# C times h of the short convolution in SBUF, group norm matmuls one slot later, sums of squares from slot 34, two buffers for the sample's C

## What was changed

The product C times h goes back into `p_c` in SBUF, where ScalarE's first tap, the history and VectorE's taps read it, and no longer into the PSUM bank of h. A bank of h is then free after that product ("shm") and no longer after the last tap ("shu"), and `p_c` waits for the last tap. `pick` counts 1.5 us for a bank of h. In odd slots the product goes ahead of the other channel group's tap. The sample's C takes turns between two buffers. The group norm steps "g" and "n" come a slot later (two slots where the sample rides along), but for chunk 3. The 8 sums of squares for the next norm, on slots 25, 27, ... 39 behind c0 before, are on slots 34 to 41, and their closing steps on d0 + 5 and d0 + 6. The sequence steps of the sample are spread over 20 slots, before over 22.

```diff
@@ -56,7 +56,7 @@
 
 
 GROUP_US = {512: 1.73, 128: 0.45}
-HELD_US = dict(sc=1.0, sh=3.5, sb=1.5, gs=1.0, os=1.5, gd=1.0, od=1.5, wo=1.5)
+HELD_US = dict(sc=1.0, sh=1.5, sb=1.5, gs=1.0, os=1.5, gd=1.0, od=1.5, wo=1.5)
 
 
 def cast_group(b):
@@ -215,8 +215,7 @@
 
         b = min(range(4), key=lambda i: self.held[i])
         self.clock = max(self.clock, self.held[b]) + GROUP_US[NT[q]]
-        late = GROUP_US[512] * 2 if kind == "sh" and cc == 0 and q != SMP else 0.0
-        self.held[b] = self.clock + late + (1.5 if q == SMP else HELD_US[kind])
+        self.held[b] = self.clock + (1.5 if q == SMP else HELD_US[kind])
         return b
 
     def gated(self, l, k, half, gate, out, wg, wo, tl):
@@ -297,7 +296,8 @@
             for step, o in STEP.items():
                 if ci == SMP and step in ("g", "n"):
                     continue
-                self.put(min(c0 + (base + o) * u, d0 + 1), step, c)
+                late = 1 if step in ("g", "n") and ci != 3 else 0
+                self.put(min(c0 + (base + o + late) * u, d0 + 1), step, c)
         if k == 0:
             self.put(c0, "csxs", l)
             self.put(d0, "csss", l)
@@ -309,9 +309,9 @@
             self.put(d0, "ssmp", l)
         nid = (1, k + 1) if k < 3 else (2, 2)
         for j, it in enumerate(self.sums(l, *nid, "pool")):
-            self.put(c0 + (25 + 2 * j) * u, *it)
-        self.put(d0 + 2 * v, "st", (l,) + nid, 5)
-        self.put(d0 + 3 * v, "rs", (l,) + nid, 5)
+            self.put(c0 + (34 + j) * u, *it)
+        self.put(d0 + 5, "st", (l,) + nid, 5)
+        self.put(d0 + 6, "rs", (l,) + nid, 5)
         for j, it in enumerate(self.applies(l, *nid)):
             self.put(d0 + (14 + j if k < 3 else 8 + 2 * j), *it)
         if k < 3:
@@ -321,7 +321,7 @@
                     self.put(b0 + 3 if (k, j) != (0, 1) else d0, "lda", l, b)
                 elif j < 5:
                     self.put(d0 + 1, "lda", l, b)
-                o = d0 + 2 + 22 * j // n
+                o = d0 + 2 + 20 * j // n
                 if j == 2 and n > 5:
                     self.put(o + 3, "lda", l, b + 3)
                 self.put(o - 2, "qa", l, b)
@@ -871,7 +871,7 @@
             smp = k == SMP
             wait_w(s["wn"])
             X = EXT[l]
-            free = dict(x=("sx" if smp else "tap", i), z=("zs", i), sc=("scc", i), sh=("shm" if smp else "shu", i), sb=("sb", i), gs=("gt", i),
+            free = dict(x=("sx" if smp else "tap", i), z=("zs", i), sc=("scc", i), sh=("shm", i), sb=("sb", i), gs=("gt", i),
                         gd=("gt", i), os=("m1", i), od=("od", i), wo=("res", (l, 1, k, m)))[kind]
             bank(s["bank"], *free)
             out = pb(s["bank"], NT[k])
@@ -1198,12 +1198,12 @@
             l, k, m, i = s["l"], s["k"], s["m"], s["i"]
             ac.wait_ge("psc", i)
             if k == SMP:
-                if m > 0:
-                    ac.wait_ge("shm", AT["sh", l, k, m - 1])
-                ac.acopy(s_tmp[0][:], pb(s["bank"], 128), "scc", i)
+                if m > 1:
+                    ac.wait_ge("shm", AT["sh", l, k, m - 2])
+                ac.acopy(s_tmp[m % 2][:], pb(s["bank"], 128), "scc", i)
             else:
                 if m >= 2:
-                    ac.wait_ge("shm", AT["sh", l, k, m - 2])
+                    ac.wait_ge("shu", AT["sh", l, k, m - 2])
                 elif k > 0:
                     ac.wait_ge("mm", (l, k - 1, 7))
                 else:
@@ -1231,8 +1231,8 @@
             elif m == 0 and l == 1:
                 ac.wait_ge("ssp", 0)
             ac.wait_ge("shm", i)
-            ac.act(p_u[m % 2][:], pb(s["bank"]), AF.Identity, scale=w(2))
-            ac.acopy(hist_s[:, m, :], pb(s["bank"], 2, 510), "shh", i)
+            ac.act(p_u[m % 2][:], p_c[m % 2][:], AF.Identity, scale=w(2))
+            ac.acopy(hist_s[:, m, :], p_c[m % 2][:, 510:512], "shh", i)
 
         def gate(s):
             l, k, i = s["l"], s["k"], s["i"]
@@ -1541,11 +1541,11 @@
                     ve.wait_ge("ast", (l, 0))
                 ve.wait_ge("scc", AT["sc", l, k, m])
                 ve.wait_ge("psh", i)
-                ve.tt(pv[:, :, 2:10], seq3(s_tmp[0][:]), seq3(ps), ALU.mult, "shm", i)
+                ve.tt(pv[:, :, 2:10], seq3(s_tmp[m % 2][:]), seq3(ps), ALU.mult, "shm", i)
                 return
             ve.wait_ge("scc", AT["sc", l, k, m])
             ve.wait_ge("psh", i)
-            ve.tt(ps, p_c[m % 2][:], ps, ALU.mult, "shm", i)
+            ve.tt(p_c[m % 2][:], p_c[m % 2][:], ps, ALU.mult, "shm", i)
 
         def short_tap(l, k, m, d):
             i = AT["sh", l, k, m]
@@ -1560,7 +1560,7 @@
             ub = p_u[m % 2]
             ve.wait_ge(*(("shh", i) if d == 1 else ("su1", i)))
             last = d == 2 and k == 0
-            ve.stt(ub[:, d:512], pb(S[i]["bank"], 512 - d), w, ub[:, d:512], ALU.mult, ALU.add, "su1" if d == 1 else ("shu" if last else "su2"), i)
+            ve.stt(ub[:, d:512], p_c[m % 2][:, 0:512 - d], w, ub[:, d:512], ALU.mult, ALU.add, "su1" if d == 1 else ("shu" if last else "su2"), i)
 
         def short_carry(l, k, m):
             i = AT["sh", l, k, m]
@@ -1698,10 +1698,9 @@
                     carried_s(s["l"], s["k"])
             elif kind == "sh":
                 l, k, m = s["l"], s["k"], s["m"]
+                short_m(s)
                 if m % 2:
                     short_tap(l, k, m - 1, 1)
-                short_m(s)
-                if m % 2:
                     short_tap(l, k, m - 1, 2)
                     short_carry(l, k, m - 1)
             elif kind == "sb":
```

## The program it belongs to

```python
h = modulate(rmsnorm(x, norm_mix), sh2, sc2)
proj = h @ w_in
z, xbc, dt_raw, sc_b, sc_c, sc_h, gate_ssd, gate_sc = _split(proj, ...)
# Mamba-2 SSD branch
xbc_c, new_buf_xbc = causal_dwconv(xbc, buf_xbc, ssd_conv_w)
...
y, s_new = ssd_scan(xh, dt, a, bs, cs, s_ssm)          # in chunks of 128 tokens
y = group_rmsnorm(y * jax.nn.silu(z), ssd_norm, SSD_GROUPS)
y_ssd = y @ w_out_ssd
# short gated convolution branch: W_out(B * conv3(C * h))
u, new_buf_sc = causal_dwconv(sc_c * sc_h, buf_sc, sc_conv_w)
y_sc = (sc_b * u) @ w_out_sc
# gated merge, one output projection
merged = jax.nn.sigmoid(gate_ssd) * y_ssd + jax.nn.sigmoid(gate_sc) * y_sc
x = x + g2[:, None, :] * (merged @ w_o)
```

## The kernel as it stood

| | before |
|---|---|
| time, median of 3 | 3715.05 us |
| profiled execution, its own time | 3718.67 us |
| its span, slowest core (cores 3699.2 to 3717.1) | 3717.1 us |
| TensorE (PE) busy | 3510.1 us, 94% |
| VectorE (DVE) busy | 1723.1 us, 46% |
| ScalarE (ACT) busy | 1497.6 us, 40% |
| GpSimd (POOL) busy | 815.3 us, 22% |
| granted clock of TensorE, mean of the cores | 0.988 to 0.991 |
| 840 to 910 us (tile 1, layer 0): PE, DVE, ACT busy of 70 us | 64.73, 57.66, 43.20 us |
| one GpSimd add of 128x512 f32 (E from t_ac and Rb) | 1058 ns |
| share of PE in the chain of work that ended last | 75% |

### Its profile

One profiled execution on the slowest core, in us unless ns is written; L12 is line 12 of the kernel. 1 busy time (PEld: TensorE's weight loads), 2 busy tenths in 40 slices (PEclk: granted clock), 3 DMA queues, 4 the chain that ended last, 5 costly groups with the idle time before them and its releaser, 6 DMA issues.

```text
span 3717.1 us, 59776 instructions; the slowest of 8 cores (3699.2 to 3717.1 us)
## 1 busy us (share of the span) xinstructions
PE 3510.1 (94%) x22207; PEld 1763.8 (47%) x22207; DVE 1723.1 (46%) x3530; ACT 1497.6 (40%) x2638; POOL 815.3 (22%) x996
## 2 busy tenths in 40 slices
PE   4999999889999998999999999999999999899998
PEld 2554445544444444554445544455444444455443
DVE  3332227657575843323223222376666676432333
ACT  4221216646565653313213112266565656331232
POOL 1110102424334340101101101024252535100000
PEclk9999999999999999999999999999999999999999
DMA  8899876596866545787846768444858554455363
GB/s 154 148 140 155 128 121 173 156 255 193 221 199 190 159 120 120 131 125 125 130 86 121 124 129 138 94 140 133 266 170 246 173 184 140 119 90 91 48 131 84
DMA packets 139493, 543.83 MB, mean 146 GB/s; under 512 B 17712, under 2 KB 19408, under 8 KB 137168
## 3 DMA queue, kind: packets, MB, share of 16 engines
q0 software_dynamic: 54560, 230.81, 38.6%
q1 hardware_dynamic: 84656, 309.20, 25.5%
HBM read 717.43 MB, written 91.05 MB: 218 GB/s over the span
## 4 chain that ended last, share of the span: by engine, by line
PE 75%; DVE 8%; ACT 6%; DMA 6%; issue 4%; POOL 1%; DVEq 0%; SPq 0%; POOLq 0%; ACTq 0%
PE psum L506 75%; DMA ws<-ffn_w_gu 3%; DVE n_tmp L494 1%; ACT L503 1%; DMA ws<-wscr 1%; ACT E L503 1%; ACT n_tmp L503 1%; ACT Rb L503 1%; DVE E L494 1%; ACT psum L503 1%; DVE xdt L485 1%; DVE vT L485 1%; DVE x L494 0%; DVE psum L485 0%; DVE sT L485 0%
## 5 line engine op out<-in xcount | busy, mean ns | idle before, releaser
L506 PE MATMUL psum<-P,ws 128*128 128x512 bf16 x5120 | 1160.8, 383 | 55.8 <-DMA ws<-ffn_w_gu 17.0
L506 PE MATMUL psum<-Q,ws 128*128 128x512 bf16 x5120 | 1146.6, 381 | 33.4 <-DVE vT L485 11.2
L506 PEld LDWEIGHTS psum<-P,ws 128*128 128x128 bf16 x5120 | 494.6, 99 | 640.6 <-issue 97.9
L506 PEld LDWEIGHTS psum<-Q,ws 128*128 128x128 bf16 x5120 | 493.3, 98 | 608.1 <-issue 53.7
L485 DVE TENSOR_TENSOR hid<-f_sg,psum 128x512 bf16<-128x512 f32 (+1 forms) x440 | 267.4, 608 | 910.7 <-PE psum L506 865.9
L506 PE MATMUL psum<-hid,wdq 128*128 128x512 bf16 (+1 forms) x3520 | 650.4, 347 | 0.5 <-DMA wdq<-ffn_w_down 0.5
L503 ACT ACTIVATE f_sg<-psum 128x512 f32<-128x512 f32 (+1 forms) x440 | 233.4, 531 | 820.3 <-PE psum L506 819.9
L506 PEld LDWEIGHTS psum<-hid,wdq 128*128 128x128 bf16 x3520 | 314.2, 98 | 331.4 <-issue 1.2
L494 DVE SCALAR_TENSOR_TENSOR x<-psum,modT,x 128x512 f32<-128x512 f32 x192 | 144.0, 750 | 487.9 <-PE psum L506 487.8
L518 POOL DMA_DIRECT2D ws<-ffn_w_gu x176 | 93.9, 538 | 613.4 <-PE psum L506 608.1
L503 ACT ACT_TABLE_LOAD x130 | 166.8, 1283 | 135.9 <-DVE xS L485 75.4
(11 more groups left out here) (211 smaller groups left out, 3482.4 us busy)
## 6 DMA issues: line engine op xcount, KB each, us to landing
ws<-wscr SPq DMA_DIRECT2D x336, 512.0 KB, 4.6
ws<-ffn_w_gu POOLq DMA_DIRECT2D x176, 512.0 KB, 9.2
wdq<-ffn_w_down POOLq DMA_DIRECT2D x64, 704.0 KB, 8.2
ws<-w_ada POOLq DMA_DIRECT2D x72, 512.0 KB, 7.7
Rb<-ascr SPq DMA_DIRECT2D x64, 512.0 KB, 5.2
wscr<-w_in POOLq DMA_DIRECT2D x50, 512.0 KB, 13.1
xscr<-x SPq DMA_DIRECT2D x32, 512.0 KB, 8.6
x<-xscr SPq DMA_DIRECT2D x32, 512.0 KB, 10.3
```

What stands on the lines that cost most here:

```text
L506: self.put(self.e.matmul(out, lhsT=lhsT, rhs=rhs, start=start, stop=stop), name, key)
```

## Forecast, written ahead of the run

TensorE, busy 94%, was taken to set the time, with only about 207 us idle to win. Savings of 14, 6, 8 and 5 us made 33; less a third, 22 us, giving 3693 us, range 3677 to 3708.

## Measured

Change in run time: +1.4%.

| | before | after |
|---|---|---|
| time, median of 4 | 3718.14 us | 3771.46 us |
| ratio to before | | 1.0135, interval 1.0119 to 1.0152 |
| span of the profiled execution, slowest core | 3717.1 us | 3771.0 us |
| PE busy | 3510.1 us | 3531.2 us |
| PE not busy (span less busy) | 207.0 us | 239.8 us |

The kernel is 1.35% slower, about 50 us. Of the 53.9 us between the two spans, 32.8 us are more idle time of TensorE and 21.1 us are matmuls that took longer. VectorE, with the same 3530 instructions, is 33.0 us busier. In some executions, whatever the kernel, the cores of one die run at a lower granted clock and take longer; ratios are of executions without this, and where every execution of a run had it, times of the other die's cores are given.

The account below looks back on a forecast made before the run.

Parts of the forecast that it names:

- The instructions that read SBUF in place of PSUM I cost as equal: Costing of VectorE and ScalarE instructions that read the product from SBUF: no added time against reading PSUM.
- VectorE's lateness sets TensorE's waits in this stage: In the mixer TensorE waits for banks VectorE has not read out; VectorE is busy 57.66 of 70 us.
- Banks that come free earlier: In the mixer, four banks rotate, giving a bank of B about three groups to come free: 14 of 19.4 us for vT.
- The norm steps a slot later: Group norm's matmuls wait for xd, 10.0 us in all; a slot is longer than most of these waits: 8 us saved.
- For the sample 11 us were counted: Sample's waits: second buffer removes 6 of 6.6 us for s_tmp, and 5 of 13.4 us go for p_sg and vTs.
- The way to slower that was named: Packed sums of squares come late among GpSimd's adds, holding TensorE some 3 us in each of 8 tiles: 24 us, 3724 us.
- One third was to be given back: Of 33 us gained, a third returns because a TensorE that waits less runs into VectorE or a weight load elsewhere.

## Afterwards

### Why the prediction was wrong

It forecast 22 us less, 3693 us in a range of 3677 to 3708, and 0.06 for slower. Measured: 3771.46 us against 3718.14, ratio 1.0135 (interval 1.0119 to 1.0152).

The main cause is one operand. With the product C times h in SBUF, each later tap of the short convolution (a scalar_tensor_tensor of VectorE) has both tensor inputs in SBUF, and it and GpSimd's instructions that read SBUF hold each other up. The taps rose from 744 to 904 ns in the mean, the longest from 751 to 1641 ns. Moving the product to SBUF and nothing else, with the old order of the banks, gave 1.0134 (1.0111 to 1.0158), as much as the whole change; with GpSimd's reading operations turned into memsets the same move gave 0.9965 against 0.9976 with the product in PSUM. The Trainium skill, "SBUF — State Buffer", section "Who interferes with whom", states this as a rule: "A DVE instruction with two SBUF inputs contends with a GpSimd instruction that reads SBUF, not with one that only writes it". The runs agree on both halves, the second by the tap of 0.75 us beside a memset.

Point by point:

- "The instructions that read SBUF in place of PSUM I cost as equal." This is the step that failed. Alone they are about equal (749 against 743 ns in the median); beside GpSimd's reads they are not, and the profile before had GpSimd busy 25.13 us of the 70 from 840 to 910 us, where VectorE was busy 57.66. The price was 20.5 us more in the taps and 33.0 us more VectorE time over all. The trace of before had a sign of it: an add of two columns with both inputs in SBUF took up to 536 ns, with a median of 160; with GpSimd's reads turned into memsets none took more than 164.
- That VectorE's lateness sets TensorE's waits in this stage was right, and it turned against the change: the added time reappeared as waits for three things that VectorE makes: yg, the gated output of the scan (24.1 us, new), xd, the scan's decayed input (16.1, before 10.0), and vT, the short branch's product with B (17.6).
- Banks that come free earlier were to save 14 of the 19.4 us of waiting for vT; 1.8 us came. With the product in SBUF and the old order of the banks TensorE waited 45.4 us for vT and the ratio was 1.0134; with the new order 16.6 us, but 29.0 for xd and 20.5 for yg, and the ratio was 1.0135. The banks were where VectorE's lateness showed: given another order, TensorE waited at xd and yg. What the new order would save with the taps not held up was not run.
- The norm steps a slot later were to save 8 us of the wait for xd. Alone they cost 0.46% (1.0030 to 1.0062), some 17 us, though the wait for xd fell from 10.0 to 0.9 us: that for vT rose from 19.4 to 39.1. The prediction looked at one wait of TensorE only. On ScalarE the step slid behind the next chunk's exponentials, VectorE stood 3.34 us at the scaling where it had not stood before, and TensorE waited 4.30 us in place of 1.42. In the whole change this cost does not simply add up: with only these steps put back the ratio was 1.0165 (1.0099 to 1.0231), no gain that can be told. VectorE stood 24.8 us at the scaling in place of 64.5, but the taps met GpSimd's reads more and took 126.1 us in place of 115.8, and the wait for xd rose to 27.9 us. That the one made up for the other is read from these numbers and was not tested by itself.
- For the sample 11 us were counted, 6 of them for a second buffer for its C (s_tmp), and TensorE's waits for s_tmp, VectorE's p_sg and vTs fell by 13.8 us, from 20.0 to 6.2. The size held, by luck and not by the mechanism. With the second buffer and the old banks the wait for s_tmp was 7.5 us; with one buffer and the new banks 2.8. The wait for p_sg went with the new banks as well, and that for vTs with the later norm steps: with these alone it was 0.6 us, before 5.2.
- The way to slower that was named, sums of squares that come late on GpSimd, was not the one. The wait of TensorE for the last of them fell from 3.8 to 0.9 us. Together with the closer sequence steps of the sample they cost something else: 16.8 us over both layers in tile 0, between the first gate group of the SSD branch and the output projection, where loads of the sample's states (s0T_in) start 2.6 us later, measured from the step before. With sums and sequence steps put back the ratio was 1.0122 (1.0090 to 1.0155), not to be told from the whole. Which of the two, the sums or the closer sequence steps, delays those loads was not tried.
- One third was to be given back at other places. What no term held is the clock: after a wait of 3.93 us in the changed kernel, and one of 4.30 us with the later norm steps alone, matmuls ran at the lower of its two levels, 1.2 GHz, for a while, where from 880 to 915 us of the kernel before 2.4 was granted throughout. TensorE was 21.1 us busier with the same matmuls, 39% of the 53.9 us between the spans. That this is the clock is an estimate: on the profiled cores the mean granted clock went from 0.988 to 0.981, which over 3771 us is 26 us.

### What to carry to other kernels

Before an operand is moved from PSUM to SBUF to free a bank, count the SBUF inputs of every VectorE instruction that then reads it, and look at what GpSimd reads at that time: a tap went from 0.74 to as much as 1.64 us. The greatest duration of instructions that have two SBUF inputs already shows whether they meet. When a step of one engine is moved later, follow it on each engine that has a part in it; what it lands behind on the slowest queue can cost more than the wait that it removes. And where VectorE was 82% busy in a stage and was held up further, a new order of the banks moved the place of the wait and took no time off.

### What the runs showed of the hardware

- The contention acts both ways and on small instructions too: four adds of GpSimd took 4.93 us in place of 4.06, and a VectorE add of two columns 0.88 us in place of 0.16. The median does not show it (743 and 749 ns for the taps); the greatest and the mean do.
- A short instruction can stand beside several of GpSimd's. In the changed kernel two taps of the sample, of 0.35 us each in the median, took 5.00 us (one of them 4.63) beside four adds of GpSimd that were not longer than alone (start, us):

```profile
658.77 5.00 DVE L494 SCALAR_TENSOR_TENSOR p_sg<-p_sg,vecsT 128x128 f32<-128x128 f32 x2
```

```profile
659.59 4.02 POOL L485 TENSOR_TENSOR E<-t_ac,Rb 128x512 f32<-128x512 f32 x4
```

- Beside memsets of GpSimd, which only write, the taps of the prompt took 0.75 us at the most, and the adds of two columns 0.16.
- One wait of 3.93 us was followed by twelve transposes in 1.40 us in place of 0.83, and one of 4.30 us by 16 matmuls in 5.66 us in place of 3.62. The mean granted clock, the median of cores 0 to 3, was 0.990 before and 0.982 after, with the same matmuls and more waiting; in the two stretches looked at, the clock fell during a long wait or just behind it.
